# Modulation on four column strips of TensorE, four of its six vectors moved behind the projected prompt tiles

## What was changed

Modulation computes `silu` into a tile of 32 columns, two of them used. The 1024 columns of a vector are cut into four parts of 256, and the matmul of part g writes partitions 32g to 32g+31 of one PSUM tile, so that the four parts stand on four column strips of the array; the rows that carry results are two of each strip. `w_mod` is loaded by whole vectors, 4 MB each, into two buffers. Two vectors are computed in the modulation block, which then turns them into columns. The first half of `w_in` follows them in the queue. The rest of `w_in` and the other four vectors of `w_mod` are loaded in the block of the prompt's projection; TensorE computes vectors 2 and 3 behind the first projected tile and vectors 4 and 5 behind the second. The rows are stored at the end of that block.

```diff
+VECS = 6
+STRIP, STRIPS = 32, 4
+VW = D // STRIPS
+EARLY = 2
+
+def modulate(nc, pe, keep, v):
+    pe.wait_ge(keep["w_mod_in"][v % 2], (v // 2 + 1) * 16)
+    if v:
+        pe.wait_ge(keep["mod_ready"], v)
+    rows = keep["mod_rows_ps"]
+    wm = keep["wm"][v % 2]
+    for c in range(DC):
+        for g in range(STRIPS):
+            mm = nc.tensor.matmul(rows[g * STRIP:(g + 1) * STRIP, :], keep["silu"][:, c, :],
+                                  wm[:, c, g * VW:(g + 1) * VW], start=(c == 0), stop=(c == DC - 1),
+                                  skip_group_check=True)
+    mm.then_inc(keep["mod_done"], 1)
+
+def add_bias(nc, dve, keep, v):
+    dve.wait_ge(keep["mod_done"], v + 1)
+    rows = keep["mod_rows_ps"]
+    nc.vector.tensor_tensor(keep["mod"][:, v, :], rows[:], keep["mod_bias"][:, v, :], ALU.add
+                            ).then_inc(keep["mod_ready"], 1)
+
+def load_w_mod(sp, io, keep, v):
+    if v >= 2:
+        sp.wait_ge(keep["mod_done"], v - 1)
+    w_mod = io["w_mod"].rearrange("(c p) n -> p c n", p=P)
+    sp.dma_start(keep["wm"][v % 2][:], w_mod[:, :, v * D:(v + 1) * D]).then_inc(keep["w_mod_in"][v % 2], 16)
...
 def modulation(nc, io, keep):
...
         def _(sp):
+            sp.dma_start(c_t[:], io["c_t"]).then_inc(small_in, 16)
+            for v in range(EARLY):
+                load_w_mod(sp, io, keep, v)
             sp.dma_start(keep["ident"][:], io["ident"]).then_inc(keep["ident_loaded"], 16)
...
+            sp.dma_start(keep["w_in_a"][:, :, 0:VA], w_in[:, :, 0:VA]).then_inc(keep["w_in_first"], 16)
             sp.wait_ge(zeroed, 1)
             for slot in (0, 3, 4, 13):
                 sp.dma_start(io["kb"][slot], zeros[:]).then_inc(stored, 16)
                 sp.dma_start(io["vb"][slot], zeros[:]).then_inc(stored, 16)
...
+            sp.wait_ge(stored, 16 * 8)
...
         def _(pe):
             pe.wait_ge(silu_ready, 1)
...
+            for v in range(EARLY):
+                modulate(nc, pe, keep, v)
             pe.wait_ge(keep["ident_loaded"], 16)
+            for v in range(EARLY):
+                pe.wait_ge(keep["mod_ready"], v + 1)
+                for a in range(2):
+                    mm = nc.tensor.transpose(cols[:, 2 * v + a, :], keep["mod"][:, v, a * P:(a + 1) * P],
+                                             keep["ident"][:])
             mm.then_inc(cols_done, 1)
...
 def projection(nc, io, keep, seq):
...
             pairs(sp, emit)
+            if not side:
+                w_in = io["w_in"].rearrange("(c p) n -> p c n", p=P)
+                sp.dma_start(keep["w_in_a"][:, :, VA:], w_in[:, :, VA:2048]).then_inc(keep["w_in_loaded"], 16)
+                sp.dma_start(keep["w_in_b"][:], w_in[:, :, 2048:INW]).then_inc(keep["w_in_loaded"], 16)
+                for v in range(EARLY, VECS):
+                    load_w_mod(sp, io, keep, v)
+                sp.wait_ge(keep["mod_ready"], VECS)
+                for g in range(STRIPS):
+                    sp.dma_start(
+                        io["mod_rows"].rearrange("s (v n) -> s v n", n=D)[:, :, g * VW:(g + 1) * VW],
+                        keep["mod"][g * STRIP:g * STRIP + 2, EARLY:, :]).then_inc(mod_stored, 16)
+                sp.wait_ge(mod_stored, 16 * STRIPS)
...
                 side_rows(SIDE_ORDER[2])
+                if not side:
+                    for v in range(EARLY + 2 * b, EARLY + 2 * b + 2):
+                        add_bias(nc, dve, keep, v)
                 chain.close()
...
+                if not side:
+                    for v in range(EARLY + 2 * b, EARLY + 2 * b + 2):
+                        modulate(nc, pe, keep, v)
             pairs(pe, emit)
```

More of the change, by code:

```diff
@@ L87, in close @@
         self.n = 0
+VECS = 6
[24 more added lines that the diff above has]
+    sp.dma_start(keep["wm"][v % 2][:], w_mod[:, :, v * D:(v + 1) * D]).then_inc(keep["w_mod_in"][v % 2], 16)
 def modulation(nc, io, keep):
-    CH, BUFS = 512, 4
-    NCH = 6 * D // CH
     with ExitStack() as ctx:
@@ L101, in sem @@
             return ctx.enter_context(nc.semaphore(name))
-        wm = [sb(f"wm{b}", [P, DC, CH]) for b in range(BUFS)]
         c_t = sb("c_t", [P, 2 * DC])
@@ L106, in modulation @@
         sig = sb("sig", [P, 2 * DC])
-        silu = sb("silu", [P, 2 * DC])
-        bias = sb("bias", [2, 6 * D])
-        mod = sb("mod", [2, 6 * D])
         zeros = sb("zeros", [P, P])
[L111 to L115, removed]
+        cols = ctx.enter_context(nc.psum_tensor("cols", [P, 4, P], F32))
+        small_in, bias_in = sem("m_small_in"), sem("m_bias_in")
         exped = sem("m_exped")
         silu_ready = sem("m_silu_ready")
-        row_done = sem("m_row_done")
-        row_copied = sem("m_row_copied")
-        mod_ready = sem("m_mod_ready")
         cols_done = sem("m_cols_done")
-        zeroed = sem("m_zeroed")
+        zeroed, bias_zeroed = sem("m_zeroed"), sem("m_bias_zeroed")
         stored = sem("m_stored")
         block = ctx.enter_context(nc.Block())
-        w_mod = io["w_mod"].rearrange("(c p) n -> p c n", p=P)
         @block.sync
         def _(sp):
+            sp.dma_start(c_t[:], io["c_t"]).then_inc(small_in, 16)
+            for v in range(EARLY):
+                load_w_mod(sp, io, keep, v)
             sp.dma_start(keep["ident"][:], io["ident"]).then_inc(keep["ident_loaded"], 16)
[L130 to L140, removed]
+            w_in = io["w_in"].rearrange("(c p) n -> p c n", p=P)
+            sp.dma_start(keep["w_in_a"][:, :, 0:VA], w_in[:, :, 0:VA]).then_inc(keep["w_in_first"], 16)
             sp.wait_ge(zeroed, 1)
@@ L144, in _ @@
                 sp.dma_start(io["vb"][slot], zeros[:]).then_inc(stored, 16)
[L146 to L153, removed]
+            sp.wait_ge(stored, 16 * 8)
         @block.scalar
         def _(act):
-            act.wait_ge(small_in, 32)
+            act.wait_ge(bias_zeroed, 1)
+            for g in range(STRIPS):
+                act.dma_start(keep["mod_bias"][g * STRIP:g * STRIP + 2, :, :],
+                              io["b_mod"].rearrange("(v n) -> v n", v=VECS)[:, g * VW:(g + 1) * VW]
+                              .partition_broadcast(2)).then_inc(bias_in, 16)
+            act.wait_ge(small_in, 16)
             nc.scalar.activation(neg_e[:], c_t[:], ACT.Exp, scale=-1.0).then_inc(exped, 1)
@@ L162, in _ @@
             chain = Chain(dve, keep["vector_chain"])
-            dve.sem_inc(row_copied, 2)
+            nc.vector.memset(keep["mod_bias"][:], 0.0).then_inc(bias_zeroed, 1)
             nc.vector.memset(zeros[:], 0.0).then_inc(zeroed, 1)
+            chain(nc.vector.memset(keep["silu"][:], 0.0))
             chain(nc.vector.memset(keep["eps"][:, 0:1], RMS_EPS))
@@ L169, in _ @@
             chain.then(nc.vector.reciprocal(sig[:], neg_e[:]))
[L170 to L180, removed]
-            dve.wait_ge(cols_done, 1)
-            chain(nc.vector.tensor_copy(keep["mod_cols"][:], cols[:, 0:4 * DC]))
+            nc.vector.tensor_tensor(keep["silu"][:, :, 0:2], c_t[:].rearrange("p (c s) -> p c s", s=2),
+                                    sig[:].rearrange("p (c s) -> p c s", s=2), ALU.mult).then_inc(silu_ready, 1)
+            dve.wait_ge(bias_in, 16 * STRIPS)
+            chain(nc.vector.tensor_scalar(keep["mod_bias"][:, 1:3, :], keep["mod_bias"][:, 1:3, :], 1.0, None,
+                                          ALU.add))
+            chain.then(nc.vector.tensor_scalar(keep["mod_bias"][:, 4:6, :], keep["mod_bias"][:, 4:6, :], 1.0, None,
+                                               ALU.add))
+            for v in range(EARLY):
+                add_bias(nc, dve, keep, v)
+            dve.wait_ge(cols_done, 1)
+            turned = cols[:].rearrange("p a (g r) -> p a g r", r=STRIP)
+            by_strip = keep["mod_cols"][:].rearrange("p (v g a s) -> p v g a s", v=2, g=STRIPS, s=2)
+            for v in range(EARLY):
+                for a in range(2):
+                    chain(nc.vector.tensor_copy(by_strip[:, v, :, a, :], turned[:, 2 * v + a, :, 0:2]))
             chain.close()
@@ L188, in _ @@
             pe.wait_ge(silu_ready, 1)
[L189 to L197, removed]
-            pe.wait_ge(keep["ident_loaded"], 16)
-            for c in range(2 * DC):
-                mm = nc.tensor.transpose(cols[:, 2 * c:2 * c + 2], mod[:, c * P:(c + 1) * P],
-                                         keep["ident"][0:2, 0:2])
+            for v in range(EARLY):
+                modulate(nc, pe, keep, v)
+            pe.wait_ge(keep["ident_loaded"], 16)
+            for v in range(EARLY):
+                pe.wait_ge(keep["mod_ready"], v + 1)
+                for a in range(2):
+                    mm = nc.tensor.transpose(cols[:, 2 * v + a, :], keep["mod"][:, v, a * P:(a + 1) * P],
+                                             keep["ident"][:])
             mm.then_inc(cols_done, 1)
@@ L359, in projection @@
         stored = [sem(f"stored{b}") for b in range(2)]
+        if not side:
+            mod_stored = sem("mod_stored")
         block = ctx.enter_context(nc.Block())
```

(8 more changed lines are left out.)

## The program it belongs to

```python
mod = (silu(c) @ w_mod + b_mod)              # w_mod: 1024 x 6144
sh1, sc1, gt1, sh2, sc2, gt2 = split(mod, 6)
h = x * (1 + sc1) + sh1
proj = h @ w_in                               # w_in: 1024 x 2304 -> q, k, v of two groups of heads
x = LN1(alpha * x + (1 + gt1) * mixer(h))     # local and dilated attention, one output projection
h = x * (1 + sc2) + sh2
x = LN2(alpha * x + (1 + gt2) * PEER(h))      # product keys, top 16 of 16384 experts per head, gathered rows
```

## The kernel as it stood

| what | value |
|---|---|
| median time of three executions | 4313.74 us |
| span of the profiled execution | 4316.2 us |
| PE busy | 3423.3 us (79%) |
| DVE busy | 3050.6 us (71%) |
| POOL busy | 2662.2 us (62%) |
| moved | 1499.25 MB, mean 347 GB/s |
| twelve loads of `w_mod` | 2048.0 KB each, median 9.1 us to landing |

### Its profile

One profiled execution on the slowest core, in us unless ns is written; L12 is line 12 of the kernel. 1 busy time (PEld: TensorE's weight loads), 2 busy tenths in 40 slices (PEclk: granted clock), 3 DMA queues, 4 the chain that ended last, 5 costly groups with the idle time before them and its releaser, 6 DMA issues. The chain is left out here.

```text
span 4316.2 us, 36452 instructions
## 1 busy us (share of the span) xinstructions
PE 3423.3 (79%) x10274; PEld 1721.9 (40%) x10274; DVE 3050.6 (71%) x7017; ACT 799.9 (19%) x1604; POOL 2662.2 (62%) x2632
## 2 busy tenths in 40 slices
PE   7876796677776644888888888888888888888887
PEld 1444353444444432433433333333333333333333
DVE  1139676888888857777777777777777777777774
ACT  0242011444444421111111101101101011111100
POOL 0000365665555535777777777777777777777775
PEclk9898898788888877999999999999999999999999
DMA  9321698977777758999999999999999999999998
GB/s 332 120 116 51 231 316 282 368 286 282 281 276 284 267 201 332 419 420 416 419 417 412 415 418 411 419 416 412 418 414 414 415 416 415 413 415 416 413 405 322
DMA packets 435797, 1499.25 MB, mean 347 GB/s; under 512 B 47284, under 2 KB 67764, under 8 KB 433332
## 3 DMA queue, kind: packets, MB, share of 16 engines
q0 software_dynamic: 368640, 1342.34, 79.1%
q1 hardware_dynamic: 51640, 127.55, 7.9%
q10 hardware_dynamic: 15360, 27.53, 1.7%
HBM read 1463.91 MB, written 33.33 MB: 347 GB/s over the span
## 5 line engine op out<-in xcount | busy, mean ns | idle before, releaser
L1700 PE MATMUL e_acc<-e_up,e_diag 128*128 128x512 f32 x4096 | 1964.0, 627 | 317.1 <-DMA e_up<-in_up,e_idx 216.0
L1603 DVE CUSTOM_DVE_ANT_0 e_down<-e_down,e_h_ps 128x1024 f32<-128x1024 f32 x1024 | 1243.9, 1219 | 662.7 <-DMA e_down<-in_down,e_idx 660.5
L1700 PEld LDWEIGHTS e_acc<-e_up,e_diag 128*128 128x128 f32 x4096 | 770.8, 197 | 1469.2 <-issue 832.5
L1530 POOL DMA_INDIRECT e_up<-in_up,e_idx x1024 | 1005.0, 981 | 332.6 <-issue 272.5
L1530 POOL DMA_INDIRECT e_down<-in_down,e_idx x1024 | 989.1, 966 | 354.2 <-issue 248.3
L272 POOL DMA_INDIRECT w_in_a<-in_up,a_idx_up x192 | 214.2, 1116 | 274.4 <-DVE sums L303 221.7
L546 PE MATMUL p_acc<-w_in_a,p_h1t 128*128 128x512 f32 x640 | 282.7, 600 | 44.7 <-DVEq L467 44.7
L1136 PE MATMUL a_turn<-ident_sb,a_prob 128*128 128x128 f32 x784 | 143.0, 322 | 190.2 <-ACT a_prob_t L816 158.7
L1333 ACT ACTIVATE e_gate_e<-e_best,e_neg_b 128x16 f32<-128x16 f32 x64 | 19.7, 308 | 1459.0 <-DVEq L1386 1459.0
L264 POOL DMA_INDIRECT w_in_a<-in_down,a_idx_down x192 | 226.8, 1181 | 73.9 <-issue 52.3
L303 DVE SCALAR_TENSOR_TENSOR sums<-w_in_a,a_wgt,sums 128x1024 f32<-128x1024 f32 x192 | 261.3, 1361 | 10.9 <-DVE a_wgt L294 2.7
(11 more groups left out here) (210 smaller groups left out, 3369.0 us busy)
## 6 DMA issues: line engine op xcount, KB each, us to landing
wm<-in_w_mod SPq DMA_DIRECT2D x12, 2048.0 KB, 9.1
w_in_a<-in_w_in SPq DMA_DIRECT2D x4, 4096.0 KB, 19.4
e_down<-in_down,e_idx POOLq DMA_INDIRECT x1024, 9.5
e_up<-in_up,e_idx POOLq DMA_INDIRECT x1024, 9.5
w_in_a<-in_w_query SPq DMA_DIRECT2D x1, 8192.0 KB, 26.4
p_xt<-in_x_t SPq DMA_DIRECT2D x10, 512.0 KB, 3.7
scratch_qt<-p_qk_t ACTq DMA_DIRECT2D x10, 512.0 KB, 2.7
a_q_t<-scratch_qt SPq DMA_DIRECT2D x20, 256.0 KB, 6.3
```

The source lines that it names most:

```text
L1530: pool.indirect_dma_start(ring, None, table, bass.IndirectOffsetOnAxis(ap=index, axis=0)).then_inc(landed, 16)
L1603: nc.vector.tensor_tensor_reduce(row, row, h2_ps[:], 1.0, 0.0, ALU.mult, ALU.add, dots[n % 2][:, s:s + 1]).then_inc(dotted, 1)
L1700: mm = nc.tensor.matmul(acc[t % 2][:, c * 512:(c + 1) * 512], diag[n % 2][:, s, :], up[:, r % RING, c * 512:(c + 1) * 512], start=n % PH = ...
```

## Timing with the edit

The edit saved 0.96% of the run time.

The changed kernel takes 4272.82 us (median of four executions, 4268.60 to 4274.93) against 4313.48 us: ratio 0.9904, 95% interval 0.9890 to 0.9918. It is faster by 40.7 us. Measured again later, beside seven more executions of the kernel before, it took 4278.00 us against 4316.07 us, ratio 0.9914 (0.9897 to 0.9930).

A forecast was written before the change was run, and what follows sets the result against it. The prediction took TensorE to bound the modulation, with the DMA nearly as full. From 4313.7 us it took 59 us for the earlier projection and added 28 us given back: about 4282 us, range 4270 to 4308 us.

The forecast's parts named there:

- TensorE bounds the modulation, and the DMA is nearly as full: Modulation before the change: 96 matmuls take 84.6 us, 14.1 us a vector, while w_mod and w_in (34.6 MB) move at 332 GB/s.
- The projection starts at 49 us: First projection: 12.6 MB at 332 GB/s take 38 us behind 2 us of start, so it starts 59 us earlier.
- 4313.7 - 59 + 28: Whole kernel: time before, less the projection's earlier start, plus the time given back, makes 4282.7 us.
- the 28 us: Behind the projected tiles: time given back for the four vectors computed there, added in the sum.
- the forecast's sum: Whole kernel: 4313.7 - 59 + 28 = 4282.7, about 4282 us.
- If all four strips run together, about 4272 us: Modulation matmuls: with all four strips at once a vector takes 4 us and the kernel about 4272 us.
- the wait for vector 3's load: Vectors behind the tiles, all four strips together: vector 3 waits some microseconds for its load.
- whatever is gained there reaches the end: First 176 us, where the blocks run one after another: whatever they gain reaches the kernel's end.
- Strips in turn: about 4319 us: Strips run in turn: two vectors ahead delay the projection to 55 us, four behind cost 60 us; kernel about 4319 us.

## Afterwards

### Why the forecast held, and which of its terms were off

The forecast was 4282 us, 4270 to 4308 us; the measured 4272.8 us lies near the lower end of it.

**The main cause.** The kernel gained 40.7 us because the first projection no longer waits for the whole modulation, and because the four vectors put behind the projected tiles are cheap, and they are cheap because the matmuls of four column strips run at once. The projection started at 43.6 us in place of 108.5 us, 64.9 us earlier. The four vectors, 3.66 us each and 15.9 us with the short waits between them, and a wait of 3 us for the rest of `w_in` are the larger terms of the 17.1 us that were given back, so that attention started 47.8 us earlier. Neither half does it alone. With the same matmuls ordered strip after strip a vector took 11.5 us, and the kernel 4314.4 us against 4314.8 us of the kernel before, no measurable gain. With all six vectors on four strips ahead of the projection, and the second half of `w_in` still behind its start, the loads set the start, at 85.1 us, and the kernel took 4303.9 us, 10.9 us less than before.

**"TensorE bounds the modulation, and the DMA is nearly as full": right, and it was the key to what comes next.** Between its first and its last matmul in the kernel before PE was busy for 84.59 of 84.64 us, at a DMA share of 0.98. With TensorE's part cut to 3.7 to 5.9 us a vector, the loads took over: in the changed kernel the second vector waited 4.35 us for its load, and in the kernel with six vectors ahead each one behind the first waited 4.3 to 4.9 us. What starts the projection is then the bytes ahead of it, 12.6 MB in place of 34.6 MB. SyncE's own wait list for the changed kernel's first 45 us (who waited, for what: us in total, times, longest us) shows what the modulation block waited for last: the small zero stores, which stand in the queue behind the first half of `w_in` (the wait is listed under L130, the line that opens and closes the block).

```profile
SPq L130 <- DMA scratch_vb<-zeros: 5.7, 1, 5.7
```

TensorE had both vectors done by 31.3 us, and the input's load could only be issued at 37.96 us.

**"The projection starts at 49 us": mis-sized by 5.4 us.** The rate was taken as 332 GB/s, the mean of a slice of the page that also holds emptier time at its beginning and end (266 GB/s in its first 11 us, 200 GB/s from 95.7 us to its end at 107.9 us). While the changed kernel's loads ran, they ran faster. Windows of the changed kernel (first to last us, length; busy us of PE, PEld, DVE, ACT, POOL; granted TensorE clock, DMA share, GB/s):

```profile
15.00:21.10 6.10, 5.86 (x64) 3.04 (x64) 0.00 (x0) 0.00 (x0) 0.00 (x0) 1.00 1.02 409
25.40:31.30 5.90, 5.87 (x65) 2.72 (x66) 0.00 (x0) 0.00 (x0) 0.00 (x0) 0.61 1.02 406
81.00:84.70 3.70, 3.67 (x65) 1.98 (x64) 0.29 (x1) 0.66 (x2) 0.00 (x0) 1.00 0.64 222
```

At 409 GB/s 12.6 MB take 31 us, not 38 us. The empty ends of the slice are only part of this: between the first and the last matmul of the modulation before (11.06 to 95.70 us) the trace of the kernel before shows 359 GB/s, by which 12.6 MB take 35 us. The rest came with the change, which loads whole vectors into free buffers, where later chunks had to wait until TensorE freed theirs (in the kernel before SyncE waited eight times for these matmuls, 50.6 us in all; in the changed kernel's first 45 us, never); what of this raised the rate was not tested.

```profile
11.06:95.70 84.64, 84.59 (x192) 16.40 (x192) 7.47 (x11) 0.00 (x0) 0.00 (x0) 1.00 0.98 359
```

A rate for a stretch is read from a window inside it.

**"4313.7 - 59 + 28": the 28 us are the term that failed.** They stand for the four vectors behind the tiles, and no run shows them: the four held PE for 15.9 us, 3.66 us for each and the short waits between them. In the changed kernel the first 0.1 us of a vector behind a tile already holds four records (window 80.9 to 81.1 us):

```profile
81.01 0.42 PE L107 MATMUL mod_rows_ps<-wm,silu 128*32 128x256 f32 x4
```

Read one by one in the trace, the records of this vector start in fours: three gaps of 6 to 7 ns, and the next four 0.216 us after the first (0.240 us for the first step). Sixteen such groups make the 3.66 us. In the order strip after strip, records that follow each other on one strip start 0.216 us apart, one by one, so four records in 7 ns steps are taken to be four strips. A time near a quarter of the 28 us came only when the order was written for two strips at a time: a vector then took 6.27 us and the kernel 4289.3 us, 7 us above the forecast's sum. Behind the tiles four strips are 11.5 / 3.66 = 3.1 times as fast as strip after strip; what sets this factor was not tested.

**"If all four strips run together, about 4272 us": right in its sum, by errors that cancel.** That it came out to 1 us is luck. The projection started 5.4 us earlier than the sum had it, and the wait for vector 3's load that it named did not come: the second vector behind a tile waited only 0.64 us, for the bias addition that frees the one PSUM tile. So the gain was 47.8 us at the start of attention, where the sum had about 41 us; and the sum said that whatever is gained there reaches the end, while by the medians 7 to 9 us of it do not. With both kernels traced a second time the start of attention moved by 47.5 us and the span by 40.3 us. No single stage accounts for it: in every trace of the new arrangement prompt attention is 1 to 3 us longer and the sample's projection 0.3 to 1.6 us. Why is not shown.

**"Strips in turn: about 4319 us": the strongest way to no gain was named rightly.** Run so, the kernel took 4314.4 us: no gain, and a little less loss than feared, since a vector behind a tile took 11.5 us and not 15 us.

### What to carry to other kernels

When a stage has to feed several later ones, ask which part of its output the next stage needs, and count the bytes that must land ahead of that stage: here 12.6 MB in place of 34.6 MB gained nothing as long as the deferred matmuls were slow (0.4 us), the fast matmuls alone 10.9 us, and both together 40.7 us. The order of issue of these thin matmuls on column strips decided what they cost: 3.66 us a vector when consecutive matmuls met different strips, 11.5 us when they met the same one, so that swapping two loops took the whole gain away. A change's gain at the point where it acts and its gain at the end are two numbers; measure both.

### What the runs showed of the hardware

- Strips overlapped a little even in the order strip after strip. The trace shows the records 0.216 us apart except at a change of strip, where the last four records of one strip and the first four of the next start in pairs within 0.03 us of each other. That is why a vector took 11.5 us and not 64 x 0.216 = 13.8 us.
- A vector between waits of 4.3 us took 5.9 us, one right behind a projected tile 3.66 us. In the windows above the granted clock was 0.61 in the first case (0.50 from 25.4 to 29.9 us, 0.98 from there to 31.3 us) and 1.00 in the second. In the very first vector the groups of four started 0.43 us apart up to 19.5 us and 0.21 us apart after it, though the window's row shows 1.00 throughout; so that row is not to be trusted there. The loads bounded that stretch (both vectors were done at 31.3 us, the next block's first transfer was issued at 37.96 us), so it cost nothing.
- Single executions of one kernel differed by more than expected: the kernel before ran from 4311.9 to 4325.6 us over sixteen executions, the kernel that goes strip after strip from 4305.4 to 4320.2 us over ten. A difference of 5 us in this kernel needs many executions, and the loss behind the start of attention, whose cause is open, is hardly larger.
